# The MLP of a hybrid decoder layer: all of the up-projection first, the down-projection as one product by seven products of quarters

## The chip, the cores and the metric

The kernel is one program on one core of a Trainium2 chip. Its engines are TensorE (PE; its weight loads are listed as PEld), VectorE (DVE), ScalarE (ACT), GpSimd (POOL) and SyncE (SP), which here issues nearly all DMAs. They run their instruction lists in order and wait for one another by semaphores. The metric is the device time of one execution in microseconds, as the median of several runs. A difference of about 0.2% can be told from none.

## The reference, cut to what matters

```python
D_MODEL = 1024; SEQ = 1024; D_FF = 4 * D_MODEL; N_META = 16

def reference(...):
    h = concatenate([meta_tokens, x])                      # 1040 rows
    mix = hybrid_mixer(rmsnorm(h, norm_mix_pre), ...)      # attention beside a state space model
    h = h + rmsnorm(mix, norm_mix_post)
    f = square(relu(rmsnorm(h, norm_mlp_pre) @ w_mlp_up)) @ w_mlp_down
    h = h + rmsnorm(f, norm_mlp_post)
    return h[:, N_META:]
```

Only the line with `f` and what follows it is touched: for 1024 rows, an up-projection 1024 x 1024 by 1024 x 4096, ReLU and square, and a down-projection 1024 x 4096 by 4096 x 1024. Everything is float32. The kernel multiplies in a format with a shorter mantissa: each operand is split into a high half (a rounded copy) and a low half (what the copy leaves), and a product takes three passes: high x high, high x low, low x high (`PASSES`).

## The kernel before

Phases follow one another in each engine's list: `phase_norm`, `phase_project`, `phase_attend`, `phase_rest`. The last holds the end of the mixer and the MLP. The transposed, normalised rows stand in `hmT` (128 partitions x 8 blocks x 1024 rows, as `HM` high and low). A matmul has 128 contraction rows, 128 output partitions and 512 columns, and writes one of the 8 PSUM banks (`ps`).

**First 512 hidden columns.** `up_bank` (L2780) makes 8 banks of 24 matmuls; banks 4 to 7 need all rows. `high` and `square` make ReLU and square, the high half `f1hi` and the low half `f1lo`. `down_first` (L2794) multiplies them by `w_mlp_down` in 192 matmuls into `acc`, the float32 sums of the output in SBUF. Beside it VectorE makes the tables below.

**The other 3584 columns** go in 14 groups of 256 (`FIRST_SUB` to `SUBS - 1`, a hardware loop on each engine). The up-projection of a group is one level of Winograd's form of Strassen's product: with the weights in quarters A11, A12, A21, A22 and the rows in quarters B11 to B22, seven products of quarters do the work of eight. `PRODUCTS` = A11, S1, S2, S4, S3, A12, A22, where S1 = A21 + A22, S2 = S1 - A11, S3 = A11 - A21, S4 = A12 - S2, and the matching tables T1 to T4 are made once from `hmT`. The quarter A21 is loaded into the room of S3, and so called. `product` (L2814) takes 12 matmuls, 84 for the seven. Some products add to what a PSUM bank holds; three copies are set aside (`kept`, L3069) and added by VectorE (`total`, L3332).

For each group GpSimd (`up_quarters`, L2547 and L2551) scales the four loaded quarters by the norm's weights and makes the four sums; ScalarE rounds seven high halves (`weights_high`, L3064) and GpSimd makes seven low halves (L2569). Results get ReLU on ScalarE (L3082), square on VectorE (L3338), high half (L3084) and low half (L3344). Then `down_sub` (L2828) multiplies the group's 256 hidden columns by two blocks of 128 rows of `w_mlp_down` in 16 banks of 6 matmuls, and VectorE adds each bank to `acc` (`down_add`, L3304). In the last group the sums go the other way: `acc` is copied into PSUM and the matmuls add to it, two banks per tile of 128 rows, and each finished tile gets row statistics (L3128, L500 to L515), is scaled (L3508) and added to the output by a GpSimd DMA (L2587); the last tile goes by SyncE (L2488).

SyncE loads the quarters of the next group as soon as the product that uses the old one is done (`load_quarters`, L2467):

```python
sp.wait_ge(sem("v_up"), UP + of_sub(G - 1, 7, PRODUCTS.index(q) + 1))
sp.dma_start(raw(q), up_q[G, e, i]).then_inc(sem("x_quarters"), 16)
```

and GpSimd starts a group when all four are there (`pool.wait_ge(sem("x_quarters"), of_sub(G, 64, 64))`).

Of the kernel before, what the change touches and what calls it, by code (L numbers as in the profile page):

```python
# [14 lines left out]
F32 = mybir.dt.float32  # L15
# [81 lines left out]


# [4 lines left out]
def setup(nc, io):  # L103
# [38 lines left out]
    k.d_mix = dr("d_mix", (SEQ, D), F32)  # L142
    k.blocks = []
# [402 lines left out]
u_landed0 u_landed1 u_landed2 u_landed3 s_bT_in s_cT_in s_z_in s_bt_in s_xh_in0  # L546
""".split()
# [1563 lines left out]
DN = 2 * NT  # L2111
UP = 2 * FT


def phase_rest(k):
# [9 lines left out]
    f1, o = pair("f1", [P, FT, SEQ], o)  # L2125
    o_acc = o
    acc, o = m.at("acc", [P, NT, D], F32, o)
    relu, _ = m.at("relu", [P, 2, 512], F32, k.o_relu)
    slot = lambda n: O_RING + 4096 * n
    T1 = [x[:, 0:4, 512:1024] for x in HM]  # L2130
    T2, _ = pair("t2", [P, 4, 512], slot(0))
    T3, _ = pair("t3", [P, 4, 512], slot(4))
    T4, _ = pair("t4", [P, 4, 512], slot(8))

    def plain(name, shape, o):
        a, o = m.at(name + "_a", shape, F32, o)
        b, o = m.at(name + "_b", shape, F32, o)
        return a, b

    ROOM = ((T1, [x[:, 0:4, 512:1024] for x in plain("hm", [P, KD, SEQ], O_R)]), (T2, plain("t2", [P, 4, 512], slot(0))),  # L2140
            (T3, plain("t3", [P, 4, 512], slot(4))), (T4, plain("t4", [P, 4, 512], slot(8))))
    mats, raws = {}, {}
    for name, o in (("A11", O_STAGE), ("A22", O_STAGE + 4096), ("S1", k.o_relu), ("A12", slot(12)), ("S2", slot(13)), ("S3", slot(14)), ("S4", slot(15))):
        mats[name], _ = pair("w" + name, [P, 4, P], o)
        raws[name] = plain("w" + name, [P, 4, P], o)[1]
# [1483 lines left out]
```

## Time and profile before

| | us |
|---|---|
| median of three runs | 1593.65 (1592.31 to 1594.42) |
| span of the profiled execution, first to last instruction | 1591.2 |
| median less that span | 2.45 |
| start of the first MLP matmul | 918.6 |
| start of the first group of 256 | 1008.3 |
| end of the last matmul | 1580.8 |

The profile is one execution. A matmul's entry runs from its start to its modelled end, and the next starts before that end; the distance from one to the next is read from how many stand in how many microseconds of the chain of waits. A group of instructions is named by its line, engine and operation, then what it writes and reads, the shape, count, busy time, mean ns of one, and the idle time before them with its releaser.

### The profile page before, as it was taken

Reading aid. Unit: us, or ns where it says so; the run is one execution under the profiler, and the core shown is the slowest. Engines: PE = TensorE matmul, PEld = TensorE weight load, DVE = VectorE, ACT = ScalarE, POOL = GpSimd, SP = SyncE. Lnnn points to the kernel's source line nnn. Section 1 sums busy time; section 2 is a strip of 40 time slices with the busy share of each in tenths; the row PEclk is TensorE's granted clock in tenths of the full one; section 3 lists DMA queues with packets and bytes.
Section 4 is the critical chain, followed back from the end, with each engine's and each line's share of the span. In section 5 each row is a group of like instructions: output and inputs, shape, how many; then the busy total and the mean of one; then the engine's idle time right before and its main releaser. Section 6 shows DMA issues by size and latency. Waiting matters only on the chain.

```text
span 1591.2 us, 23529 instructions
## 1 busy us (share of the span) xinstructions
PE 1570.3 (99%) x8143; PEld 1350.8 (85%) x8143; DVE 942.5 (59%) x1596; ACT 619.3 (39%) x1188; POOL 815.2 (51%) x772
## 2 busy tenths in 40 slices
PE   9999999999999999999999999999999999999997
PEld 8999998878888898788887888888888888888886
DVE  5857525267767768677788758744444444444446
ACT  5322211245444445566664442333332222232235
POOL 7534453164776548843332341755555555555552
PEclk9999999999999999999999999999999999999999
DMA  6454512235555454798977620111111111111115
GB/s 213 110 153 124 156 54 73 64 102 171 177 161 167 135 169 142 275 332 312 350 266 260 229 93 14 53 53 53 53 52 47 53 48 51 52 47 53 53 59 120
DMA packets 180264, 204.77 MB, mean 129 GB/s; under 512 B 16344, under 2 KB 143168, under 8 KB 180192
## 3 DMA queue, kind: packets, MB, share of 16 engines
q1 hardware_dynamic: 179184, 200.17, 39.0%
q0 software_dynamic: 1008, 3.67, 1.3%
q8 instruction: 41, 0.67, 0.2%
q14 instruction: 31, 0.25, 0.1%
HBM read 134.49 MB, written 69.30 MB: 128 GB/s over the span
## 4 chain that ended last, share of the span: by engine, by line
PE 89%; DVE 4%; POOL 2%; DMA 2%; ACT 1%; issue 1%; SPq 0%; DVEq 0%; ACTq 0%; POOLq 0%
PE ps L2828 18%; PE ps L2814 17%; PE ps L809 7%; PE ps L868 6%; PE ps L2749 4%; PE ps L2673 4%; PE ps L1783 4%; PE ps L2780 3%; PE ps L2794 3%; PE ps L1752 2%; PE ps L1769 2%; PE ps L824 2%; PE ps L840 2%; PE ps L1700 2%; PE ps L1722 2%; PE ps L453 1%
## 5 line engine op out<-in xcount | busy, mean ns | idle before, releaser
L3304 DVE TENSOR_TENSOR acc<-ps,acc 128x512 f32<-128x512 f32 x208 | 142.3, 690 | 114.9 <-PE ps L2828 114.9
L173 POOL TENSOR_TENSOR ring<-stage,zero 128x512 fp32r<-128x512 f32 (+2 forms) x83 | 91.9, 1107 | 181.0 <-DMA stage<-w_in 48.4
L2828 PE MATMUL ps<-wdhi,fshi 128*128 128x512 f32 x416 | 161.8, 389 | 0.0
L2828 PE MATMUL ps<-wdlo,fshi 128*128 128x512 f32 x416 | 161.8, 389 | 0.0
L2828 PE MATMUL ps<-wdhi,fslo 128*128 128x512 f32 x416 | 161.8, 389 | 0.0
L2575 POOL TENSOR_TENSOR wdlo<-wd_b,wdhi 128x512 fp32r<-128x512 f32 x56 | 70.7, 1297 | 141.6 <-ACT wdhi L3074 141.6
L3332 DVE TENSOR_TENSOR ps<-ps,fs_b 128x512 f32<-128x512 f32 x42 | 29.3, 699 | 149.9 <-PE ps L2814 149.9
L175 POOL TENSOR_TENSOR ring<-stage,ring 128x512 fp32r<-128x512 f32 (+2 forms) x83 | 110.9, 1336 | 6.5
L2673 PE MATMUL ps<-ring,s_aT 128*128 128x512 f32 x384 | 96.8, 397 | 0.7 <-issue 0.4
L3069 ACT ACTIVATE fs_b<-ps 128x512 f32<-128x512 f32 x42 | 25.2, 599 | 184.3 <-PE ps L2814 184.3
L809 PE MATMUL ps<-hThi,ring 128*128 128x346 f32 (+1 forms) x480 | 94.4, 325 | 0.0
L2828 PEld LDWEIGHTS ps<-wdhi,fshi 128*128 128x128 f32 x416 | 78.1, 188 | 16.3
L2828 PEld LDWEIGHTS ps<-wdhi,fslo 128*128 128x128 f32 x416 | 78.1, 188 | 16.2
L2828 PEld LDWEIGHTS ps<-wdlo,fshi 128*128 128x128 f32 x416 | 78.1, 188 | 16.1
L2673 PEld LDWEIGHTS ps<-ring,s_aT 128*128 128x128 f32 x384 | 70.3, 188 | 16.4 <-issue 1.4
L2749 PE MATMUL ps<-ring,s_aT 128*128 128x512 f32 x336 | 80.7, 397 | 0.9 <-DVE ring L3191 0.5
L868 PE MATMUL ps<-hThi,ring 128*128 128x512 f32 x256 | 80.4, 394 | 0.8 <-DVE dt L1135 0.8
L2547 POOL TENSOR_TENSOR wS_b<-wS_b,par 128x512 f32<-128x512 f32 x14 | 15.3, 1090 | 128.7 <-DMA wA_b<-w_mlp_up 128.7
L809 PEld LDWEIGHTS ps<-hThi,ring 128*128 128x128 f32 x480 | 78.8, 189 | 0.2
L2749 PEld LDWEIGHTS ps<-ring,s_aT 128*128 128x128 f32 x336 | 62.2, 188 | 16.3 <-DVE ring L3191 1.1
L2498 POOL TENSOR_TENSOR s_y<-s_y,s_off 128x512 f32<-128x512 f32 x16 | 21.8, 1362 | 89.8 <-DVE s_y L3162 89.8
L1877 ACT ACTIVATE pThi<-ps 128x512 fp32r<-128x512 f32 (+3 forms) x112 | 51.3, 507 | 34.1 <-PE ps L1769 34.1
(502 smaller groups left out, 4590.8 us busy)
## 6 DMA issues: line engine op xcount, KB each, us to landing
wd_b<-w_mlp_down SPq DMA_DIRECT2D x28, 512.0 KB, 3.9
wA_b<-w_mlp_up SPq DMA_DIRECT2D x42, 256.0 KB, 2.7
stage<-w_in SPq DMA_DIRECT2D x40, 256.0 KB, 2.7
stage<-w_out SPq DMA_DIRECT2D x28, 256.0 KB, 3.9
xt<-x SPq DMA_DIRECT2D x8, 512.0 KB, 7.5
d_xT<-xdT SPq DMA_DIRECT2D x8, 512.0 KB, 3.3
d_x<-x_tok SPq DMA_DIRECT2D x8, 512.0 KB, 4.6
d_zT<-zs SPq DMA_DIRECT2D x16, 256.0 KB, 2.3
```

Source lines behind the costliest of these rows:

```text
L173: pool.tensor_tensor(hi, src, k.zero[:, 0:1].broadcast_to([P, width]), ALU.add).then_inc(k.sem(fam + "_hi"), 1)
L175: pool.tensor_tensor(lo, src, hi.bitcast(F32), ALU.subtract).then_inc(k.sem(fam + "_cut"), 1)
L809: mm = pe.matmul(ps[:, base + q, 0:w], W[a][:, (8 * c + kk) % RING, P * j:P * j + P], hT[b][:, kk, c0:c0 + w], start=(kk == 0 and (a, b) = ...
L868: mm = pe.matmul(ps[:, g % 4, :], W[a][:, (8 * c + kk) % RING, P * j:P * j + P], hT[b][:, kk, c0:c0 + 512], start=(kk == 0 and (a, b) == ( ...
L1783: mm = pe.matmul(ps[:, bank, c0:512], v[a][:, u, vt, :], pT[b][:, j + 1, c0:512], start=(j < 0 and (a, b) == (0, 0)), stop=(j == last and ...
L1877: act.activation(pT[0][:, p0:p0 + np_, P * (b % 4):P * (b % 4) + P], ps[:, turn_bank(b, i, more), 0:P * np_].rearrange("p (a b) -> p a b", ...
L2575: pool.tensor_tensor(half(wd[1][:, j, :], c), half(wd_plain[:, j, :], c), half(wd[0][:, j, :], c).bitcast(F32), ALU.subtract).then_inc(sem ...
L2673: mm = pe.matmul(ps[:, MIX, :], aT[a][:, (t + 1) % 2, kk, :], W[b][:, KD * c + kk, :], start=(nth == 0 and (a, b) == (0, 0)), stop=(nth == ...
L2749: mm = pe.matmul(ps[:, unit_banks(i)[g], :], s[a][:, kk, :], W[b][:, KD * c + kk, :], start=(kk == 4 * g and (a, b) == (0, 0)), stop=(kk = ...
L2814: mm = pe.matmul(bank, mats[q][a][:, kk, :], MOVING[q][b][:, kk, :], start=(fresh and kk == 0 and (a, b) == (0, 0)), stop=(last and kk == ...
L2828: mm = pe.matmul(ps[:, 2 + n % 4, :], fs[a][:, j, P * t:P * t + P], half(wd[b][:, j, :], c), start=(j == 0 and a == 0 and b == 0), stop=(j ...
L3304: dve.tensor_tensor(part, ps[:, 2 + n % 4, :], part, ALU.add).then_inc(sem("v_added"), 1)
```

## The change

All of the up-projection now comes first. The first 512 columns are followed at once by the 14 groups, written out 14 times in place of the loop (`STEPS = 14`; i counts them). The weight tiles are double (`mats[i % 2]`), low halves are shared out (A11, S1, S2, S4 on GpSimd; S3, A12, A22 on VectorE), and a step uses PSUM banks 0 to 3 or 4 to 7 in turn. The results f stay whole in float32: ReLU and square go to eight tiles in `fa` (`fb` for one of the first two groups), viewed as quarters A11 to A22 of f by pairs of 128 hidden columns, and four sums of them (S1 to S4) are made too. Seven tiles of 256 KB per pair are stored to DRAM (`d_f`).

Then the whole down-projection, 1024 x 4096 by 4096 x 1024, is one product of the same form: seven products of quarters, each over 16 pairs, accumulated in four PSUM banks (`TOP` 0 to 3, `LOW` 4 to 7) by 12 matmuls per pair. For each of the 112 (product, pair) places a ring of 8 slots holds a tile of f and a tile of `w_mlp_down` (or of its sums T1 to T4, which GpSimd makes), loaded by SyncE when the slot's last use is over, rounded by ScalarE and completed by VectorE. Two products' banks are copied out and added between products. The last eight pairs are walked tile by tile, so that the rows' statistics can follow.

```diff
-        def down_first():
-            ... 16 banks x 4 blocks x 3 passes
-        def down_sub(G):
-            ... 16 banks x 2 blocks x 3 passes, added to acc
+        def down_tile(q, t, fresh, last):
+            p = q // PAIRS
+            base = LOW if p in (1, 3, 5) else TOP
+            for a, b in PASSES:
+                mm = pe.matmul(ps[:, base + t, :], F_AT[q % SLOTS][a][:, P * t:P * t + P], W_AT[q % SLOTS][b][:, :],
+                               start=(fresh and (a, b) == (0, 0)), stop=(last and a == 1), skip_group_check=True)
+            return mm
...
+        for i in range(STEPS):
             for n in range(7):
-                product(G, n)
-            down_sub(G)
+                product(i, n)
+        down_products()
```

SyncE, one step (i + 2 is the step that is loaded for):

```diff
+            if more:
+                load_quarter(i + 2, "S3")
+            sp.wait_ge(sem("v_sq"), done + 2)
+            store_tile(g, "A22", ftile("A22"))
+            sp.wait_ge(sem("f_sum"), done + 1)
+            store_tile(g, "S1", ftile("S1"))
+            if more:
+                load_quarter(i + 2, "A12")
+            sp.wait_ge(sem("v_sq"), done + 3)
+            store_tile(g, "A11", ftile("A11"))
+            for u, q in ((1, "S2"), (2, "S3")):
+                sp.wait_ge(sem("f_sum"), done + u + 1)
+                store_tile(g, q, ftile(q))
+            if more:
+                load_quarter(i + 2, "A22")
```

GpSimd, ahead of step 0 and per step; ScalarE per step; TensorE's wait ahead of A22:

```diff
+        pool.wait_ge(sem("m_hn"), NT)
+        for n in HEAD_USE[:-1]:
+            pool.sem_clear(sem(n))
+        weights(0)
+        first_sums(fb, 6, 0)
+        first_sums(fa, 8, 4)
+        for i in range(1, STEPS):
+            weights(i)
...
+            pool.wait_ge(sem(f"x_q{i % 2}"), 64 * (i // 2) + 64)
...
+            if i + 1 < STEPS:
+                weights_high(i + 1, HIGHS[:4])
+            relu(i, 0)
+            if i + 1 < STEPS:
+                weights_high(i + 1, HIGHS[4:])
+            for n in range(1, 4):
+                relu(i, n)
...
+                pe.wait_ge(sem("x_sum"), 3 * i + 2)
```

ScalarE, ahead of the steps (`HIGHS` = A11, S1, S2, S3, A12, S4, A22; `high_tile` makes high halves of `hmT`):

```diff
-        high(0, 1, True)
+        first_relu(1)
         high_tile(NT - 2)
-        high(0, 2, True)
+        weights_high(0, HIGHS)
+        first_relu(2)
         high_tile(NT - 1)
```

Two places in the built programs. SyncE, the loop over the groups before; raws are named by quarter, `wd` is `w_mlp_down`:

```order
L2467 DMA wA11_b_195<-w_mlp_up 128x4x128
L2466 REGISTER_ALU
L2467 ISA
L2467 DMA wS3_b_215<-w_mlp_up 128x4x128
L2467 ISA
L2467 DMA wA12_b_207<-w_mlp_up 128x4x128
L2466 REGISTER_ALU
L2467 ISA
L2467 DMA wA22_b_199<-w_mlp_up 128x4x128
```

and after, one step:

```order
L2479 DMA rA11_1_219<-w_mlp_up 128x4x128
L2479 DMA rS3_1_223<-w_mlp_up 128x4x128
L2482 DMA d_f<-fa_226 128x512 x2
L2479 DMA rA12_1_220<-w_mlp_up 128x4x128
L2482 DMA d_f<-fa_226 128x512 x3
L2479 DMA rA22_1_225<-w_mlp_up 128x4x128
L2482 DMA d_f<-fa_226 128x512 x2
```

The loads of A12 and A22 now stand behind stores of f's tiles, and so behind the squares and sums that those stores wait for.

VectorE, one group of the loop before (up to the additions to `acc`):

```order
L3332 TENSOR_TENSOR ps<-ps,fs_b 128x512
L3344 TENSOR_TENSOR fslo<-ps,fshi 128x512
L3338 TENSOR_TENSOR ps<-ps,fs_a 128x512
L3344 TENSOR_TENSOR fslo<-ps,fshi 128x512
L3338 TENSOR_TENSOR ps<-ps,fs_a 128x512
L3344 TENSOR_TENSOR fslo<-ps,fshi 128x512
L3304 TENSOR_TENSOR acc<-ps,acc 128x512 x16
```

and after, one step (L3474 `total`, L3480 `squared`, L3489 the sums of f, L3467 low halves of the next step's weights):

```order
L3474 TENSOR_TENSOR ps<-ps,f_kept 128x512
L3480 TENSOR_TENSOR fa<-ps,fa 128x512
L3467 TENSOR_TENSOR wS_0lo<-rS_0_214,wS_0hi 128x512
L3474 TENSOR_TENSOR ps<-ps,f_kept 128x512
L3480 TENSOR_TENSOR fa<-ps,fa 128x512
L3489 TENSOR_TENSOR fa<-fa 128x512
L3467 TENSOR_TENSOR wA_0lo<-rA_0_212,wA_0hi 128x512
L3474 TENSOR_TENSOR ps<-ps,f_kept 128x512
L3480 TENSOR_TENSOR fa<-ps,fa 128x512
L3489 TENSOR_TENSOR fa<-fa 128x512 x2
L3467 TENSOR_TENSOR wA_0lo<-rA_0_217,wA_0hi 128x512
```

Totals, squares and sums of this step now alternate with low halves of the next step's weights; the 16 additions to `acc` are gone, and seven of the operations have both inputs in SBUF.

## Rows read from the trace of the kernel before

**Rows 1.** The page, busy us of each engine (share of the span) and instructions.
```profile
PE 1570.3 (99%) x8143; PEld 1350.8 (85%) x8143; DVE 942.5 (59%) x1596; ACT 619.3 (39%) x1188; POOL 815.2 (51%) x772
```
**Rows 2.** Chain of waits, 930 to 1110 us: start, length, what.
```profile
930.61 5.54 PE ps L2780 x24
...
937.02 27.72 PE ps L2780 x120
...
1049.31 19.13 PE ps L2814 x84
1068.44 21.76 PE ps L2828 x96
```
**Rows 3.** The page, costliest groups: busy us, mean ns.
```profile
L2828 PE MATMUL ps<-wdhi,fshi 128*128 128x512 f32 x416 | 161.8, 389 | 0.0
```
**Rows 4.** Timeline of GpSimd in the loop: start, length, what, idle before.
```profile
1071.35 1.04 POOL L2547 TENSOR_TENSOR wS_b<-wS_b,par 128x512 f32<-128x512 f32 x1 [7.09 <-DMA wA_b<-w_mlp_up]
...
1079.57 1.29 POOL L2551 TENSOR_TENSOR wS_b<-wA_b,wS_b 128x512 f32<-128x512 f32 x1
```
**Rows 5.** Timeline of ScalarE in the loop.
```profile
1081.43 0.61 ACT L3064 ACTIVATE wS4hi<-wS_b 128x512 fp32r<-128x512 f32 x1
1081.96 0.62 ACT L3064 ACTIVATE wS3hi<-wS_b 128x512 fp32r<-128x512 f32 x1
```
**Rows 6.** Groups by line and form.
```profile
L3082 ACT ACTIVATE fs_a<-ps 128x512 f32<-128x512 f32 x48 | 28.8, 599 | 29.9 <-DVE ps L3332 29.7
...
L3338 DVE TENSOR_TENSOR ps<-ps,fs_a 128x512 f32<-128x512 f32 x48 | 33.6, 700 | 9.9 <-ACT fs_a L3082 8.0
...
L3174 DVE TENSOR_TENSOR s_gTlo<-s_y,s_gThi 128x512 fp32r<-128x512 f32 x16 | 11.1, 696 | 0.0
```
**Rows 7.** DMA issues: count, KB each, median us from issue to landing.
```profile
wA_b<-w_mlp_up SPq DMA_DIRECT2D x42, 256.0 KB, 2.7
```
**Rows 8.** Timeline of GpSimd and VectorE, 1009 to 1018 us.
```profile
1009.11 2.27 POOL L2569 TENSOR_TENSOR wS3lo<-wS_b,wS3hi 128x512 fp32r<-128x512 f32 x1
...
1010.27 2.20 DVE L3315 TENSOR_TENSOR t_b<-t2hi,t2lo 128x1024 f32<-128x1024 f32 x1
...
1013.57 2.28 POOL L2569 TENSOR_TENSOR wA22lo<-wA_b,wA22hi 128x512 fp32r<-128x512 f32 x1
...
1016.97 1.23 DVE L3315 TENSOR_TENSOR t_b<-t2hi,t2lo 128x1024 f32<-128x1024 f32 x1
1018.23 1.23 DVE L3315 TENSOR_TENSOR t_b<-t_a,t_b 128x1024 f32<-128x1024 f32 x1
```
**Rows 9.** Timeline of VectorE and GpSimd, 804 to 810 us.
```profile
804.67 4.80 DVE L3191 SCALAR_TENSOR_TENSOR ring<-stage,cols,ring 128x512 fp32r<-128x512 f32 x4
...
804.72 1.86 POOL L2498 TENSOR_TENSOR s_y<-s_y,s_off 128x512 f32<-128x512 f32 x1 [3.83 <-DVE s_y L3162]
806.66 1.61 POOL L2501 TENSOR_TENSOR s_y<-s_y,s_z 128x512 f32<-128x512 f32 x1
```
**Rows 10.** Timeline of ScalarE: the last scaled row tile.
```profile
930.13 1.15 ACT L2995 ACTIVATE m_hn<-m_h,stat 128x1024 f32<-128x1024 f32 x1 [1.00 <-DVE stat L515]
```
**Rows 11.** One line's instructions: GpSimd's semaphore clears, ns min/median/max, first and last start.
```profile
L1638 POOLq EVENT_SEMAPHORE_RANGE_CLEAR  x108: 44/44/48, 440.7 to 448.5; - x108
```
**Rows 12.** Windows: length, busy of each engine, TensorE's granted clock, DMA share, GB/s.
```profile
1583.00:1584.00 1.00, 0.00 (x0) 0.00 (x0) 0.90 (x5) 0.00 (x0) 0.41 (x1) 0.91 0.96 176
1584.00:1585.00 1.00, 0.00 (x0) 0.00 (x0) 0.93 (x3) 0.00 (x0) 0.00 (x0) 0.50 1.13 225
```
**Rows 13.** Timeline of TensorE: the trace's first matmuls and its last.
```profile
1.50 6.19 PE L459 MATMUL ps<-hTlo 128*128 128x512 f32 x15 [1.50 <-DVE hTlo L400]
...
8.22 2.11 PE L459 MATMUL ps<-hTlo 128*128 128x512 f32 x8
...
1580.45 0.39 PE L2862 MATMUL ps<-wdhi,fslo 128*128 128x512 f32 x1
```
**Rows 14.** Window with the densest transfers.
```profile
780.00:800.00 20.00, 20.00 (x114) 17.21 (x113) 15.08 (x24) 12.73 (x30) 5.21 (x5) 1.00 1.04 402
```

More of the change, by code:

```diff
@@ L96 @@
 O_KRO = 171424
+F_TILES = ("A11", "A12", "A21", "A22", "S1", "S2", "S3", "S4")
+F_KEPT = ("A11", "A12", "A22", "S1", "S2", "S3", "S4")
+PAIRS = DFF // (2 * P)
 class K:
@@ L2124, in phase_rest @@
     o_f1 = o
[L2125 to L2128, printed above, removed]
+    o_acc = o_f1 + 8 * SEQ * 4
     slot = lambda n: O_RING + 4096 * n
[L2130 to L2138 removed]
@@ L2140, in phase_rest @@
[L2140 to L2145, printed above, removed]
@@ new lines, in phase_rest @@
+    mats = [{q: pair(f"w{q}_{u}", [P, 4, P], x)[0] for q, x in O_MATS[u].items()} for u in range(2)]
+    raws = [{q: plain(f"r{q}_{u}", [P, 4, P], x + 2048) for q, x in O_MATS[u].items()} for u in range(2)]
+    o_mats_end = o_acc + 7 * 4096
+    O_FA, O_FB = o_f1 + 8 * 2048, o_f1
+    fa, fb = plain("fa", [P, 8, 512], O_FA), plain("fb", [P, 8, 512], O_FB)
+    kept_at = plain("f_kept", [P, 3, 512], O_FB)
+    o_set0 = slot(12)
+    O_F = [o_set0, o_set0 + 4096, o_set0 + 8192, O_FB + 6144, slot(0), slot(1), slot(3), slot(5)]
@@ L2482, in on_sync @@
+        sp.wait_ge(sem("v_cut"), HALF - EARLY)
+        load_quarter(0, "A11")
+        load_quarter(0, "A22")
+        sp.wait_ge(sem("m_mm"), len(UNITS))
+        load_quarter(0, "S3")
+        load_quarter(0, "A12")
+        store_first(0, 6)
+        store_sums(1, 0)
+        sp.wait_ge(sem("v_up"), UP)
         for u in range(2):
             sp.wait_ge(sem(f"m_sent{u}"), 16 * NT // 2)
-        sp.dma_start(e_h[:, :], rows(io["out"][0], TILES[LAST])).then_inc(sem("m_h_in0"), 16)
-        for c in range(2):
-            t = TILES[LAST]
-            sp.wait_ge(sem("e_half"), c + 1)
-            sp.dma_start(half(rows(io["out"][0], t), c), half(acc[:, t, :], c)).then_inc(sem("m_sent0"), 16)
@@ L2490, in on_sync @@
+        for c in (1, 0):
+            sp.wait_ge(sem("e_half"), 2 - c)
+            sp.dma_start(half(rows(io["out"][0], LAST), c), c_low[:, 3, c, :]).then_inc(sem("m_sent0"), 16)
+        sp.wait_ge(sem("e_sent"), 16 * LAST)
         sp.wait_ge(sem("m_sent0"), 16 * NT // 2 + 32)
@@ new lines, in up_sub @@
+        def up_sub(i):
+            more = i + 1 < STEPS
+            total(i, 0)
+            squared(i, 0)
+            if more:
+                weight_low(i + 1, "S3")
+            total(i, 1)
+            squared(i, 1)
+            summed_tile(i, 0)
+            if more:
+                weight_low(i + 1, "A12")
+            total(i, 2)
+            squared(i, 2)
+            summed_tile(i, 1)
+            summed_tile(i, 2)
+            if more:
+                weight_low(i + 1, "A22")
+            squared(i, 3)
+            summed_tile(i, 3)
@@ L3521, in on_vector @@
-        dve.wait_ge(sem("e_w_in"), 16)
-        last_v(0)
-        for i in range(PLAIN):
-            last_r(i)
-            last_scale(i)
-            last_v(i + 1)
-        last_weighted()
-        last_r(LAST)
-        last_sum()
+        first_square(3)
+        dve.wait_ge(sem("m_lo"), 2 * NT)
+        table_step(0)
+        table_step(1)
+        for q in ("S3", "A12", "A22"):
+            weight_low(0, q)
+        table_step(2)
+        first_square(4)
+        table_step(3)
+        table_step(4)
```

855 lines of the change are left out of this document (446 added, 409 removed).

## The prediction

> **What bounds the kernel now.** The page's busy shares come first: TensorE is busy 99% of the span, no other engine over 59% [rows 1]. In the chain of waits, nothing but matmul lines stands between 937 us and the last 50 us, and the MLP loop repeats without a gap: 84 up-projection matmuls in 19.13 us, 96 down-projection matmuls in 21.76 us [rows 2]. So a matmul of 128x512 costs 19.13/84 = 0.228 or 21.76/96 = 0.2267 us. The 389 ns in the costliest groups [rows 3] are one matmul from start to end while the next is already under way; whoever multiplies by 389 overstates every matmul saved by 1.7. Work of the other engines in the loop is free as long as it fits beside 40.89 us of matmuls per group of 256 hidden columns.
>
> **What is removed.** Before, the down-projection has 192 matmuls for the first 512 columns and 14 x 96 behind them, 1536. After, it has 7 products x 16 pairs x 4 tiles x 3 passes = 1344. The 192 saved are worth 192 x 0.2267 = 43.5 us, and that is all TensorE can gain. (Seven of the 14 S1 weight tiles move to an address where matmuls are 0.09 us per step quicker: 0.6 us, from 19.13 against 84 x 0.2267 = 19.04.) With no new wait the span would be 1591.2 - 44.1 = 1547 us.
>
> **What loses its cover.** The up steps now follow one another with only 84 matmuls, 19.1 us, each, where the same weight work on GpSimd, ScalarE, VectorE and SyncE had 40.9 us. I follow one loop that does not pass TensorE at all. In step i, GpSimd prepares the weights of step i+1. Its start waits for all four loads of that step. The last of these, A22, stands on SyncE behind the store of f's S3, which waits for VectorE's sum S3 of the step before. VectorE makes that sum behind the rounding of A12, which needs the weights that GpSimd is preparing. Counted from GpSimd's start at 0:
> - eight scalings and sums end at 9.5 (1071.35 to 1080.86 in [rows 4]);
> - ScalarE's high halves of A12, S4 and A22 start 0.53 apart [rows 5], so the ReLU of the second result starts at 9.5 + 0.05 + 3 x 0.53 = 11.15 and is 0.60 long [rows 6]: 11.75;
> - VectorE: square 0.70, sum S1 0.70 (two inputs in SBUF) [rows 6], then the low half of A12 and the total, which overlap their forerunner by 0.07 each, 0.63 apiece: 14.4;
> - ReLU 0.60, square 0.70, sums S2 and S3, 1.33: 17.05;
> - SyncE: the store and the load are issued in about 0.5, and the load lands 2.75 later (it was issued at the product's end, 1068.44 + 0.15; GpSimd starts at 1071.35 [rows 2, 4]; the median landing is 2.7 [rows 7]): 20.35.
>
> The period is thus 20.35 us even if nobody disturbs anybody, against 19.1 of matmuls. Now the sharing. GpSimd's 1.29 us operation takes 2.27, and VectorE's 1.22 us operation 2.20, when both run on SBUF operands at once [rows 8]; VectorE's operations that read PSUM keep 0.70 over the whole trace [rows 6]. Four short VectorE operations beside two of GpSimd took 4.80 us, 1.2 each [rows 9]. In the loop VectorE's low half of S3 meets GpSimd's last sum (GpSimd 0.5 later), and sum S1 and the low half of A12 meet GpSimd's four low halves (0.55 each, at most 1.1). That gives 20.35 + 0.5 + 1.1 = 21.95; three 256 KB stores lie before the load in its queue, for which I add 0.25 (bounds 0 and 0.6). I take **22.2 us**, with 20.35 and 23.5 as the ends. The lower end needs no sharing at all, against [rows 8, 9]; the upper has every exposed operation at the full 1.29 behind GpSimd.
>
> The Trainium skill, "SBUF — State Buffer", section "SBUF: two separate sides", says that a GpSimd operation and a VectorE operation with two SBUF inputs take the shared port pair as an exclusive lock, and that whichever starts first holds it while the other fully blocks. By that rule each of the two exposed VectorE operations could wait a whole GpSimd operation, and the period would come out at about 23.4, 12 x 1.2 = 14 us more than my sum. The rows [rows 8] show both slowed rather than one blocked, 2.25 us for a pair of 2.5 us of work, so they decide for 22.2.
>
> **The way into the loop.** Bank 4 of the up-projection starts at 942.56 (937.02 + 5.54, [rows 2]). It needs the last tile of hmT. ScalarE now makes that tile's high half behind seven weight roundings, which wait for GpSimd's scalings of step 0; these wait for the last scaled row (930.13 + 1.15 [rows 10]) and 37 semaphore clears of 0.073 us (108 stand from 440.7 to 448.5 [rows 11]), 2.7 us: start 934.1. Scalings 9.5, three roundings, ReLU and two high halves 3.4, and the last low half 0.9: 947.9. TensorE waits 5.3 us. VectorE then makes the tables that the first down-projection used to cover: 16 half tables at 1.24 [rows 8], three low halves and four squares, four of the 16 beside GpSimd's sums S1 to S4 of f at 2.25 instead of 1.24. The tables end at 976.1, T1's halves at 979.7; product S1 would have started at 967.5 + 5.3 = 972.8 and waits 6.9. GpSimd's next four sums, beside the low halves of T2 and T3, end at 989.4, and only there does the loop start. In step 0 product A22 waits for it as in every step, until 989.4 + 1.3 (T4's low halves) + 11.1.
>
> **The way out.** GpSimd's start for step 13 is 990.7 + 12 x 22.2 = 1257.1. A22 of step 12 starts 11.1 later, when the second total is in PSUM (high half of S3 at 7.8, ReLU 8.3, square 9.0, low half of S3 in contention 10.4, total 11.1); A22 takes 2.73, step 13 takes 19.04: 1290.0. Down needs the last ReLU, square, sum S4 and the first pair's four roundings: 3.3 us. The clock stood at the 2.4 GHz level for 3.0 us after the last matmul and then at 1.2 [rows 12, 13], so a wait of this length may lower it; a restart like the one at the trace's start (15 matmuls in 6.19 us, later 8 in 2.11 [rows 13]) costs 2.8, of which I take half, 1.5. Then 1344 x 0.2267 = 304.7. The last eight pairs are walked tile by tile, so TensorE wants the 112th pair 4.8 us after its slot came free; load, sum, two roundings take 6.6, more behind VectorE's additions: 3 us (bounds 1.5 and 5). The end: PSUM row square half as wide, then the same chain: 9.6 us against 1591.2 - 1580.84 = 10.4 [rows 13].
> Sum: 1290.0 + 3.3 + 1.5 + 304.7 + 3 + 9.6 = **1612.1 us of span**. The median stands 2.45 us above the profiled span (1593.65 against 1591.2): **1614.5 us**, 1.3% slower.
>
> **What the down stage must supply.** Per pair TensorE has 12 x 0.2267 = 2.72 us. ScalarE: two copies, 1.06 at their spacing [rows 5]. VectorE 1.24 for two low halves and, in four of seven products, GpSimd 1.29, together 2.53. VectorE and GpSimd together did 3 x 1.22 and 3 x 1.29 us of such work, 7.5, in the 6.7 from 1009.1 to 1015.8 [rows 8], so it fits, with 7% to spare. Loads: 512 KB per pair is 193 GB/s; in the first 16 pairs 1 MB, 385 GB/s, against 402 seen [rows 14]. Even at 308 GB/s it would fall 11 us behind in 16 pairs, within the eight slots' 21.8 less some 8 us of preparation. I charge nothing.
>
> **Rivals.**
> - *No sharing (faster).* If VectorE and GpSimd did not slow each other, the period is 20.35 and the loop starts 8.8 earlier: 1614.5 - 12 x 1.85 - 8.8 = 1583.5 us. The change pays from a period below about 20.5. Against it: [rows 8, 9]. Chance 9%.
> - *TensorE stays the bound.* Every chain hides: 1547 + 2.45 = 1549.5 us; with the way in and out alone paid, 1577. The undisturbed 20.35 speaks against it. 4%.
> - *The down stage starves.* If a pair with a sum takes 3.0 us (GpSimd 1.86 [rows 9] and 1.14 of VectorE's 1.24 after it), 64 pairs lose 0.28 each: 18 us more, 1633 us. For it: 7% is little. 12%.
> - *The loop at 20.2 to 20.7*, within 0.2% of before, 1590.5 to 1596.8, about what a measurement of this kernel can tell from no change: 5%.
> - *The forecast*, period 21 to 23.5: 1600 to 1630 us. 70%.
>
> The range 1594 to 1632 leaves out the first two rivals and the upper part of the starving case, about 2 in 10. Slower by over 0.2%: 70 + 12 = 82%; within: 5%; faster: 9 + 4 = 13%.
>
> **What would show it.** Right: in the chain of waits the up steps repeat every 22 us, TensorE idle some 3 us before each A22 product and released by VectorE's total; GpSimd's first scaling released by the A22 load; the matmuls still 0.2267 apart; the down stage near 305 us without a gap. Wrong: steps 19.1 us long (the loop hides), TensorE waits inside the down stage, or loads that land later than 4 us.

## The result, and the profile after

The changed kernel takes 1622.3 us (median of 4 runs, 1620.32 to 1622.92) against 1593.0 us for the kernel before (4 runs, 1592.31 to 1594.42): ratio 1.0178, interval 1.0164 to 1.0193. The profiled execution has a span of 1621.1 us against 1591.2; the sum of the prediction was made for that span, and gave 1612.1.

The page's busy line and its clock row answer to [rows 1]:

```profile
PE 1550.1 (96%) x7951; PEld 1327.4 (82%) x7951; DVE 1037.5 (64%) x1617; ACT 683.0 (42%) x1329; POOL 823.3 (51%) x746
...
PEclk9999999999999999999999988999999999999999
```

TensorE has 192 matmuls fewer, as many as the diff takes away, but it waits, and in two of the forty slices the mean granted clock fell below 90% of the full 2.4 GHz level. Both slices lie in the up-projection's steps.

The chain of waits of one up step (start, length, what) answers to the loop rows of [rows 2]; the matmul lines are gone from it:

```profile
1080.37 3.22 DMA rA<-w_mlp_up
...
1083.66 1.04 POOL rS L2640
...
1091.95 1.29 POOL rS L2644
...
1094.93 0.49 ACT fa L3198
...
1095.45 0.70 DVE fa L3480
...
1096.21 1.68 issue
1097.89 1.78 DVE wA_1lo L3467
1099.67 0.62 DVE ps L3474
...
1100.31 0.61 ACT fa L3198
...
1101.66 1.30 DVE fa L3489 x2
...
1102.98 0.32 SPq L2482
...
1103.35 3.21 DMA rA<-w_mlp_up
...
1106.62 1.04 POOL rS L2640
```

Read it as a ring: GpSimd starts the weights of the next step (1083.66), ScalarE's second ReLU stands behind its roundings, VectorE makes the sum S1 of f (shown as 1.68 of "issue" here, 1.79 on VectorE's own timeline below), the low half of A12, the total; then come the third ReLU, its square and the sums S2 and S3, SyncE's store of S3 (L2482), the load of A22 for the step after next, and GpSimd again at 1106.62. Ten such periods lie between 1037.89 and 1267.82: 22.99 us each on average, where TensorE has 19.04 us of matmuls.

VectorE's and GpSimd's timelines at the same place (start, length, what) show where most of the excess is:

```profile
1093.19 1.73 POOL L2660 TENSOR_TENSOR wA_1lo<-rA,wA_1hi 128x512 fp32r<-128x512 f32 x1
1094.87 4.24 POOL L2660 TENSOR_TENSOR wS_1lo<-rS,wS_1hi 128x512 fp32r<-128x512 f32 x3
...
1096.17 1.79 DVE L3489 TENSOR_TENSOR fa<-fa 128x512 f32<-128x512 f32 x1
1097.89 1.78 DVE L3467 TENSOR_TENSOR wA_1lo<-rA,wA_1hi 128x512 fp32r<-128x512 f32 x1
1099.59 0.69 DVE L3474 TENSOR_TENSOR ps<-ps,f_kept 128x512 f32<-128x512 f32 x1
```

While GpSimd makes its four low halves, VectorE's two operations with both inputs in SBUF take 1.8 us each; the total behind them, with an input in PSUM, takes its usual 0.69.

TensorE's timeline one step later shows its side: a wait before product A22, released by the total (L3474), and then matmuls 0.43 us apart instead of 0.2267, the 1.2 GHz level:

```profile
1113.46 0.39 PE L2926 MATMUL ps<-hmThi,wA_1lo 128*128 128x512 f32 x1
1117.47 0.76 PE L2926 MATMUL ps<-t4hi,wA_1hi 128*128 128x512 f32 x1 [3.62 <-DVE ps L3474]
1118.03 0.63 PE L2926 MATMUL ps<-t4lo,wA_1hi 128*128 128x512 f32 x1
```

In the step shown before it the wait was 1.93 us and the matmuls stayed 0.23 apart. Of the eleven steps 2 to 12, this holds for three; in the other eight some six to eight matmuls behind the wait are 0.43 apart. The slow matmuls cost nothing here, since TensorE is not on the ring; they only hide part of its waiting.

**The ledger.** The span of the changed kernel in the pieces of the forecast:

| piece | forecast | measured |
|---|---|---|
| until GpSimd starts the weights of step 1 | 989.4 | 989.73 |
| from there to its start for step 13 (12 periods) | 267.7 | 278.09 |
| from there to the first matmul of the down stage | 36.2 | 36.33 |
| down stage to its last matmul (1.5 + 304.7 + 3) | 309.2 | 308.29 |
| the end | 9.6 | 8.66 |
| span | 1612.1 | 1621.1 |

The 44 us that were to be saved, and the 30 that were lost beyond them, went into two places. S1 of step 0 starts at 980.28, where from bank 4's old start (942.56) matmuls without a wait would have reached it at 967.4: 13 us. From there to the down stage TensorE has 14 x 19.04 less A11's 2.7 = 263.8 us of matmuls and took 323.9: 60 us. The down stage took 3.6 us more than 1344 x 0.2267: seven of its first matmuls are 0.43 apart, which costs 1.7 with those beside them, and before its last 75 matmuls TensorE waited 1.50.

### The profile page after: what moved, and what is told of

Same layout as the page of the kernel before. It is cut to its first block, busy times and chain, and to the rows that moved or that the text cites. A ratio compares the mean times of both kernels' runs of the same rounds, so it can differ in the third digit from the quotient of the medians.

```text
span 1621.1 us, 22591 instructions
## 1 busy us (share of the span) xinstructions
PE 1550.1 (96%) x7951; PEld 1327.4 (82%) x7951; DVE 1037.5 (64%) x1617; ACT 683.0 (42%) x1329; POOL 823.3 (51%) x746
## 3 DMA queue, kind: packets, MB, share of 16 engines
q0 software_dynamic: 1008, 3.67, 1.2%
## 4 chain that ended last, share of the span: by engine, by line
PE 67%; POOL 11%; DVE 9%; DMA 6%; ACT 3%; issue 3%; SPq 1%; DVEq 0%; POOLq 0%; ACTq 0%
PE ps L2935 19%; PE ps L825 7%; PE ps L884 6%; POOL rS L2644 4%; PE ps L2798 4%; PE ps L1799 3%; DMA rA<-w_mlp_up 3%; POOL rA L2640 3%; PE ps L2874 2%; PE ps L1785 2%; PE ps L1768 2%; PE ps L840 2%; PE ps L856 2%; PE ps L1716 2%; PE ps L1738 2%
## 5 line engine op out<-in xcount | busy, mean ns | idle before, releaser
L2935 PE MATMUL ps<-dw_hi,df_hi 128*128 128x512 f32 x448 | 175.1, 391 | 5.0 <-DVE dw_lo L3601 5.0
L2935 PE MATMUL ps<-dw_hi,df_lo 128*128 128x512 f32 x448 | 175.0, 391 | 0.0
L2935 PE MATMUL ps<-dw_lo,df_hi 128*128 128x512 f32 x448 | 174.9, 390 | 0.0
L3596 DVE TENSOR_TENSOR df_lo<-df_raw,df_hi 128x512 fp32r<-128x512 f32 x112 | 120.6, 1077 | 46.4 <-ACT df_hi L3235 46.1
L2935 PEld LDWEIGHTS ps<-dw_hi,df_hi 128*128 128x128 f32 x448 | 84.5, 189 | 23.3 <-issue 3.8
L3601 DVE TENSOR_TENSOR dw_lo<-dw_raw,dw_hi 128x512 fp32r<-128x512 f32 x96 | 78.8, 821 | 37.9 <-ACT dw_hi L3244 21.5
L3235 ACT ACTIVATE df_hi<-df_raw 128x512 fp32r<-128x512 f32 x112 | 70.2, 627 | 75.5 <-DMA df_raw<-d_f 75.4
L2935 PEld LDWEIGHTS ps<-dw_hi,df_lo 128*128 128x128 f32 x448 | 84.4, 188 | 17.7
L2935 PEld LDWEIGHTS ps<-dw_lo,df_hi 128*128 128x128 f32 x448 | 84.5, 189 | 17.4
L3480 DVE TENSOR_TENSOR fa<-ps,fa 128x512 f32<-128x512 f32 x56 | 38.6, 689 | 86.2 <-ACT fa L3198 86.2
L3244 ACT ACTIVATE dw_hi<-dw_raw 128x512 fp32r<-128x512 f32 x96 | 60.6, 632 | 69.6 <-POOL dw_raw L2698 24.3
L3474 DVE TENSOR_TENSOR ps<-ps,f_kept 128x512 f32<-128x512 f32 x42 | 29.0, 691 | 63.4 <-PE ps L2926 63.4
```

The lines of the kernel that those rows point to most:

```text
L2935: mm = pe.matmul(ps[:, base + t, :], F_AT[q % SLOTS][a][:, P * t:P * t + P], W_AT[q % SLOTS][b][:, :], start=(fresh and (a, b) == (0, 0)), ...
L3235: act.activation(F_AT[s][0][:, :], F_RAW[s][:, :], ACT.Copy).then_inc(sem("d_fhi"), 1)
L3596: dve.tensor_tensor(F_AT[s][1][:, :], F_RAW[s][:, :], F_AT[s][0][:, :].bitcast(F32), ALU.subtract).then_inc(sem("d_flo"), 1)
L3601: dve.tensor_tensor(W_AT[s][1][:, :], src, W_AT[s][0][:, :].bitcast(F32), ALU.subtract).then_inc(sem("d_wlo"), 1)
```

## Experiments

All kernels are changes to the changed kernel, timed beside the kernel before on the same chip; a ratio is the kernel's time to that of the kernel before. "Period" is the mean distance of GpSimd's starts on a step's weights, over ten steps, from step 3 to step 13.

| kernel | span | median | ratio (interval) | period |
|---|---|---|---|---|
| the changed kernel | 1621.1 | 1622.3 | 1.0178 (1.0164 to 1.0193) | 22.99 |
| e1_load_early | 1583.9 | 1585.7 | 0.9957 (0.9943 to 0.9971) | 19.89 |
| e2_high_first | 1622.0 | 1623.6 | 1.0182 (1.0165 to 1.0199) | 22.97 |
| e3_acts_lows | 1598.2 | 1597.2 | 1.0018 (1.0008 to 1.0028) | 20.74 |
| e4_both | 1581.6 | 1583.8 | 0.9934 (0.9917 to 0.9950) | 19.88 |
| e5_loads_first | 1574.7 | 1578.5 | 0.9911 (0.9894 to 0.9927) | 19.15 |
| e6_entry | 1620.3 | 1622.3 | 1.0180 (1.0163 to 1.0197) | 23.02 |
| e7_exit | 1624.7 | 1625.6 | 1.0200 (1.0183 to 1.0217) | 22.91 |
| e8_three | 1578.1 | 1579.8 | 0.9920 (0.9902 to 0.9937) | 19.21 |
| e9_exit_later | 1568.6 | 1571.5 | 0.9865 (0.9849 to 0.9882) | 19.14 |
| e10_exit_tail | 1569.7 | 1574.1 | 0.9879 (0.9862 to 0.9895) | 19.16 |
| e11_sum_psum | 1597.9 | 1602.0 | 1.0056 (1.0039 to 1.0073) | 21.38 |
| e12_all_ends | 1568.8 | 1570.7 | 0.9858 (0.9842 to 0.9875) | 19.18 |

### The ring through SyncE's queue: e1_load_early, e5_loads_first

```diff
                 load_quarter(i + 2, "A12")
+            if more:
+                load_quarter(i + 2, "A22")
             sp.wait_ge(sem("v_sq"), done + 3)
             store_tile(g, "A11", ftile("A11"))
             for u, q in ((1, "S2"), (2, "S3")):
                 ...
-            if more:
-                load_quarter(i + 2, "A22")
```

> Only SyncE's order is changed: the load of A22 of step i+2 is issued right behind that of A12, ahead of the stores of f's A11, S2 and S3; its own wait (the A22 product of step i) is kept. Theory (the loop is closed by the place of this load in SyncE's queue): the load is issued some 4.5 us earlier in each step, GpSimd no longer waits for it beyond the end of the products, and the period falls from 22.99 to 19.1 to 19.6 us, TensorE's own time; 12 steps give 41 to 47 us, the span 1574 to 1580. Rival (VectorE and GpSimd, which slow each other, hold the loop by the second total, at GpSimd's start plus 11.1, then product A22, then the load: 11.1 + 2.7 + 3.3 plus the place behind the store of S1): the period stays at 20.5 or more, the span at 1591 or more.

One load, moved ahead of three stores in a queue and with its own wait kept, takes 37.2 us off the span: the ring runs where the forecast said it did, and with the period at 19.89 (19.86 over the eleven from step 2) this kernel is faster than the one before. It did not reach 19.1. The chain of waits of this kernel names what is next:

```profile
1101.49 0.70 DVE fa L3480
...
1102.21 1.80 DVE fa L3489
...
1104.03 0.34 SPq L2482
...
1104.41 0.43 SPq L2479
...
1104.89 3.38 DMA rA<-w_mlp_up
...
1108.34 1.55 POOL rS L2640
```

The same ring, only shorter: it now leaves VectorE at the sum S1, whose store (L2482) stands in front of the loads of A12 and A22 (L2479). The rival was right in that something of a ring stays, and wrong in its size. So the next kernel puts the loads of S3, A12 and A22 ahead of all stores of the step.

> Only SyncE's order, one step further than the load moved alone: the loads of S3, A12 and A22 of step i+2 all stand ahead of step i's stores of f (each keeps its wait for its product). With A22's load moved alone the period was 19.86 us and its chain ran through VectorE's sum S1, its store and the load of A12. Theory (what is left of the loop is that store): the load of A22 now waits for product A22 alone, GpSimd starts 3.4 to 4 us after that product's end, the second total is ready 15 us after it, 1 us before TensorE wants it: period 19.1 to 19.4, span 1573 to 1579. Rival (sharing: GpSimd's first scalings meet VectorE's sums S2 and S3 and the low half of A22, 1.5 instead of 1.04 us each): the period stays at 19.8, the span at 1584.

The period is 19.15 us and the chain of waits has nothing but matmuls in the loop, here over 21 us:

```profile
1120.85 21.34 PE ps L2924 x94
```

TensorE is the bound again. The span is 1574.7, within the 1573 to 1579 expected, and the rival (sharing keeps 19.8) fell. In all it is 46.4 us of span by the order of a few DMA issues alone. The twelve periods together are 47.1 us shorter (231.0 against 278.1); the rest nearly cancels.

### What sharing costs: e3_acts_lows, e11_sum_psum

The forecast's period was 22.2, the measured one 22.99. The disputed term is what VectorE's two exposed operations lose beside GpSimd. First GpSimd's low halves are taken out:

```diff
-            for q in ("A11", "S1", "S2", "S4"):
+            for q in ("A11", "S1", "S2", "S4") if i == 0 else ():
                 pool.wait_ge(sem("x_hi"), 7 * i + HIGHS.index(q) + 1)
...
+            relu(i, 1)
+            if i + 1 < STEPS:
+                for q in ("A11", "S1", "S2", "S4"):
+                    act.activation(mats[(i + 1) % 2][q][1][:, :, :], raws[(i + 1) % 2][q][:, :, :], ACT.Copy)...
```

> From step 1 on, GpSimd's four low halves (of A11, S1, S2 and S4) are left out; ScalarE copies the raw weights into their place behind its second ReLU, so the values of these four low halves are not the difference they should be, and GpSimd is idle while VectorE makes the sum S1 and the low half of A12. The loads stay where they are. Theory (sharing with GpSimd doubles these two VectorE operations, 1.79 and 1.78 us instead of 0.70 and 0.63): both are 0.6 to 0.7 us again and the period falls by 2.2 us to 20.8, the span by 26 us to 1595. Rival (something else than GpSimd makes them long, the writes of ScalarE or transfers): they stay near 1.8 us and the span at 1621. If sharing cost only the 1.1 us of the forecast, the period would be 21.9 and the span 1608.

VectorE's timeline in this kernel:

```profile
1109.63 0.69 DVE L3493 TENSOR_TENSOR fa<-fa 128x512 f32<-128x512 f32 x1
1110.24 0.69 DVE L3471 TENSOR_TENSOR wA_0lo<-rA,wA_0hi 128x512 fp32r<-128x512 f32 x1
```

Both are 0.69 us, and the period is 20.74, 2.25 less, as the theory said and not the 1.1 of the forecast. At the start of step 13 this kernel is 25.6 us ahead, at the end 22.9; 1.3 us of that are lost in the down stage, where it runs at the lower clock from the first matmul (0.77 us) and for longer than the changed kernel (first matmul 0.47), and 1.4 behind the last matmul. The number also fits the break-even of the prediction, a period of about 20.5: at 20.74 the whole kernel is still 0.2% behind the one before.

The second kernel leaves GpSimd alone and gives VectorE's sum S1 one operand from PSUM (the bank that the square has just read):

```diff
-            dve.tensor_tensor(ftile(dst), ftile(a), ftile(b), op)...
+            dve.tensor_tensor(ftile(dst), sub_bank(i, Y) if dst == "S1" else ftile(a), ftile(b), op)...
```

> The changed kernel, but VectorE's sum S1 of f reads its first operand from the PSUM bank that the square has just read, not from SBUF (so S1, S2 and S4 of f are other values than they should be); nothing else moves. Theory (VectorE and GpSimd shut each other out only where VectorE's operation has both inputs in SBUF; an operation waits for the other engine's whole one): the sum takes 0.70 us again instead of 1.79, the low half of A12 behind it still 1.78, the period falls from 22.99 to 21.9 and the span by 13 us to 1608. Rival (any VectorE operation beside GpSimd is slowed, the squares and totals only never met one): the sum stays at 1.8 and the span at 1621.

```profile
1108.33 0.69 DVE L3489 TENSOR_TENSOR fa<-ps,fa 128x512 f32<-128x512 f32 x1
1108.93 1.18 DVE L3467 TENSOR_TENSOR wA_0lo<-rA,wA_0hi 128x512 fp32r<-128x512 f32 x1
```

With an operand in PSUM the sum takes 0.69 us beside the same GpSimd work. The low half of A12 behind it waits too, but only 0.5 us instead of 1.1, since it now comes at another moment of GpSimd's operation; the period fell by 1.6, more than the 1.1 expected, and the span by 23 us instead of 13 (20 us of it in the twelve periods). The theory's kind of operation is right; that the second one would still pay its full 1.1 was wrong. That fits a wait for what is left of the other engine's operation, whose size depends on where in that operation VectorE arrives; the trace shows it at these places only.

A place in e6_entry (below) shows the same from the other side. VectorE runs two-input operations back to back, and one GpSimd addition of usually 1.29 us stands through all of them:

```profile
964.62 5.58 POOL L2667 TENSOR_TENSOR fb<-fb 128x512 f32<-128x512 f32 x1 [9.85 <-DVE fb L3438]
...
964.47 2.34 DVE L3455 TENSOR_TENSOR t_a<-t_b,t_c 128x1024 f32<-128x1024 f32 x2
966.74 2.35 DVE L3455 TENSOR_TENSOR t_c<-hmThi,hmTlo 128x1024 f32<-128x1024 f32 x2
969.01 0.68 DVE L3438 TENSOR_TENSOR fa<-ps,fa 128x512 f32<-128x512 f32 x1
```

VectorE keeps its 1.17 us per operation, and GpSimd ends at 970.2, 1.2 us after VectorE came to an operation that reads PSUM. This is blocking, not a shared rate. The Trainium skill, "SBUF — State Buffer", section "SBUF: two separate sides", states it as an exclusive lock on the shared port pair, with the other engine fully blocked, between a VectorE operation with two SBUF inputs and a GpSimd operation that reads SBUF. The trace agrees: 5.58 us for GpSimd's 1.29.

### The way in: e2_high_first, e4_both, e6_entry

```diff
         high_tile(NT - 2)
-        weights_high(0, HIGHS)
         first_relu(2)
         high_tile(NT - 1)
+        weights_high(0, HIGHS)
```

> Only ScalarE's order is changed: the high half of the last tile of hmT stands ahead of the seven roundings of step 0's weights, not behind them. Theory: TensorE's wait of 8.1 us before the up-projection's bank 4 goes, VectorE's tables begin some 10 us earlier but beside GpSimd's scalings, the loop starts at 975 to 980 instead of 989.7, the period stays 23.0, and the span falls by 10 to 15 us to 1606 to 1611. Rival (the tables on VectorE, slowed by GpSimd, set the entry anyway): product S1 still waits until about 978, the span falls by under 5 us.

TensorE's wait before bank 4 went, and nothing else: S1 of step 0 then waited 10.4 us, and the span is 1622.0, no difference that can be told. The rival was right. The loop started 1.9 us earlier, but 1.8 of that stand already at GpSimd's start on step 0's weights, which this edit does not touch and where a load landed sooner:

```profile
931.80 5.95 DMA rA<-w_mlp_up
...
937.81 1.04 POOL rS L2640
```

This is the changed kernel; here the load was issued at 931.19 and took 4.79 us. From that start to GpSimd's start on step 1 it is 51.9 us in the changed kernel and in six others with the same way in (e1, e5, e9 to e12; in e3 and e7, which have it too, 53.0 and 53.4), and 51.8 here. One reason why nothing came of it was an oversight in the edit: VectorE's square of the fourth result stands in front of its tables, and that result's ReLU had stayed behind the roundings. The next kernel moves that ReLU (`first_relu(3)`) ahead of the roundings as well.

> Only ScalarE's order: the last tile's high half and the fourth ReLU of the first up-projection both stand ahead of the roundings of step 0's weights. With the high half alone moved, TensorE's wait before bank 4 went but VectorE stood until 947.8 in front of its tables behind the square of that ReLU. Theory: VectorE begins the tables at 944, their end moves from 975.5 to about 971, the loop starts at 985 instead of 989.7 and the span falls by 4 to 5 us to 1616 or 1617. Rival (the tables, slowed beside GpSimd's scalings, give it back): under 2 us, as with the high half alone.

Again the rival: 1620.3. VectorE now begins its tables at 944.75, 7 us earlier than in the changed kernel, but beside GpSimd's low halves:

```profile
944.75 4.42 DVE L3455 TENSOR_TENSOR t_a<-hmThi,hmTlo 128x1024 f32<-128x1024 f32 x2
949.09 4.54 DVE L3455 TENSOR_TENSOR t_b<-hmThi,hmTlo 128x1024 f32<-128x1024 f32 x2
...
956.46 2.35 DVE L3455 TENSOR_TENSOR t_c<-hmThi,hmTlo 128x1024 f32<-128x1024 f32 x2
```

Two steps of the tables take 4.4 and 4.5 us instead of 2.35, and the tables end at 973.5 instead of 975.5. The loop starts 2.1 us earlier, 1.5 of them again by GpSimd's start on step 0: from there it is 51.3 us, 0.6 less than in the changed kernel. So 7 us at the start of the tables bought 0.6. In this kernel's chain of waits VectorE's work stands without a gap from 944.8 to 973.5: the time that TensorE waited before bank 4 was given back behind it.

> Both changes of order together (A22's load ahead of the stores of A11, S2 and S3; the last tile's high half ahead of the weights' roundings). Theory: the two savings are in different stages and add up: 45 and 12 us, span 1562 to 1570, faster than the kernel before by 1.3 to 1.8%. Rival: once TensorE is the bound, a late start of the loop is caught up in it, so that the way in is worth nothing more: the same time as with the load alone.

e4_both is 2.3 us of span better than the load alone (1581.6 against 1583.9), 1.9 us in the medians. Its loop starts 1.1 us earlier, 0.9 of them by GpSimd's start on step 0. So the savings don't get in each other's way, but that the entry is worth even 2 us is not shown, and 12 it is not.

### The way out: e7_exit, e8_three, e9_exit_later

```diff
+            if i == STEPS - 1:          # ScalarE, ahead of step 13's first ReLU; VectorE likewise
+                for q in range(4):
+                    down_high(q)
             relu(i, 0)
```

> ScalarE's and VectorE's roundings of the first four pairs of the down-projection stand at the head of step 13 instead of behind its last ReLU, square and sums; the loads were already issued then. Theory (the way out was only the order of these two engines): TensorE goes from the last A22 product straight into the down stage, 3.5 us of waiting and 1.7 us of the lower clock behind it go, the span falls by 5 us to 1616. Rival: the roundings delay step 13's totals, so that as much is lost before its product A22; span 1619 to 1622.

The rival was right, and dearer than I gave it: 1624.7. The first pair's load was not issued by then: it stands in SyncE's queue behind the last stores of step 12, one of which waits for a sum that VectorE starts at 1287.41, and goes out at 1288.98. ScalarE gets it at 1292.09, and the eight low halves hold VectorE's first total of step 13 until 1299.33. TensorE then goes through product A22 and into the down stage with matmuls 0.43 us apart:

```profile
1302.18 0.77 PE L2926 MATMUL ps<-t4hi,wA_1hi 128*128 128x512 f32 x1 [3.77 <-DVE ps L3479]
1302.75 0.63 PE L2926 MATMUL ps<-t4lo,wA_1hi 128*128 128x512 f32 x1
...
1307.44 0.63 PE L2935 MATMUL ps<-dw_hi,df_hi 128*128 128x512 f32 x1
```

> The three orders together: the loads first, the last tile's high half and the fourth ReLU ahead of the weights' roundings, the first four pairs prepared at the head of step 13. Theory: the savings lie in different stages and add: 45 + 4 + 5 us from 1621, span 1564 to 1570, 1.4 to 1.8% faster than the kernel before. Rival: the loads alone are worth 37 us as in the earlier run, the entry nothing: 1579.

e8_three holds the same mistake and shows it under a loop bound by TensorE: it waits 4.71 us before step 13's A22, and the kernel is 3.4 us of span slower than e5_loads_first. Its 1578.1 lies by the number that the rival gave, but not for the rival's reason: the loads were worth 46 us, the entry 0.6 at its start, and this exit took back more than that.

Only two pairs, and behind the second ReLU (ScalarE) and the second and third square (VectorE):

```diff
+            relu(i, 1)
+            if i == STEPS - 1:
+                act.wait_ge(sem("fresh"), 2)
+                down_high(0)
+                down_high(1)
+            relu(i, 2)
```

> The loads first (span 1574.7 alone), and in step 13 the roundings of the first two pairs of the down-projection stand behind the second ReLU (ScalarE) and behind the second and third square (VectorE), no longer behind the last sum, and not at the head of the step, where their late loads had delayed its totals. Theory (the way out is the order of these two engines, and the earlier try lost only by its place): TensorE goes straight from the last A22 product into the down stage; 3.5 us of waiting and 1.5 to 1.7 us of the lower clock go, span 1569 to 1571. Rival: the third total is again made later than A12's product ends, or pair 2 comes late; 1573 or more.

1568.6, 6.1 us less than e5_loads_first. The 3.45 us of waiting before the down stage and some 1.7 us of the lower clock behind it are gone (the prediction had charged 3.3 and 1.5), so the way out was the order of two engines. Part of this comes back before the last pair, where TensorE now waits 1.96 us instead of 1.60 and eight matmuls behind it are 0.43 apart; its last matmul ends 3.2 us earlier than in e5. The other 2.9 us lie behind that matmul, in the stores of the end (7.0 us against 9.8). With 0.9865 this kernel is clearly faster than the one before.

### The end: e10_exit_tail, and the first step: e12_all_ends

```diff
-                for g in range(PAIRS - SLOTS if last else PAIRS):
+                for g in range(PAIRS - 6 if last else PAIRS):
...
-                for q in range(ALL - SLOTS, ALL):
+                for q in range(ALL - 6, ALL):
```

> As the kernel with the loads first and the first two pairs prepared early, and the last product is walked tile by tile over its last six pairs instead of eight. Theory (TensorE wants the last pair 4.8 us after its slot came free, and its load, sum and roundings take 6.6 or more): with six pairs it is wanted 5.4 + 3.4 = 8.8 us after, so the wait of 3.5 us before the last 75 matmuls goes and the span falls by 3 to 4 us, to 1566 or 1567. Rival (VectorE's additions and row scalings of the end, 14.5 us from the last low half, become the bound, since TensorE finishes earlier behind it): under 1 us.

The wait that this edit aims at stands in the chain of waits of the changed kernel: the load for pair 111, GpSimd's sum, then the roundings, and TensorE at this pair 5.9 us after the load's start. TensorE had other pairs' matmuls for most of that time and stood idle for 1.50 us; 3.5 us, the expectation's number, is what it waited before the down stage.

```profile
1304.15 284.75 PE ps L2935 x1248
...
1589.28 2.90 DMA dw_raw<-w_mlp_down
...
1592.24 1.38 POOL dw_raw L2706
...
1595.15 17.30 PE ps L2935 x75
```

It went (in e9_exit_later it was 1.96 us and the slow matmuls behind it), and TensorE's last matmul ends at 1558.2 against 1561.6. But the span did not follow (1569.7 against 1568.6). VectorE too is done 3.4 us earlier than there. GpSimd issues the output's seven accumulating transfers (3.67 MB) from 1546.3 on, no earlier than in e9_exit_later (1545.9), and from 1554 to 1564 they run at 207 to 213 GB/s, as windows show for this kernel (length, busy times, clock, DMA share, GB/s):

```profile
1558.00:1560.00 2.00, 0.18 (x1) 0.00 (x0) 0.99 (x5) 0.89 (x3) 0.86 (x1) 1.00 1.05 207
...
1562.00:1564.00 2.00, 0.00 (x0) 0.00 (x0) 0.00 (x0) 0.00 (x0) 0.00 (x0) 0.74 1.04 207
```

The last two plain stores, 256 KB each, take 6.9 us to land here and 2.6 in e9_exit_later. So the end seems to be bound by these transfers, a rival that I had not on my list. This is read from the traces; no run changes the transfers alone.

> As the kernel with the loads first, the first two pairs early and the last six pairs tile by tile; in step 0 alone, ScalarE's first two ReLUs stand ahead of its roundings of step 1's weights, and VectorE's second total and square ahead of the low half of S3. Theory (the wait of 7.0 us before A22 of step 0 comes from the second total standing behind step 1's weights, which GpSimd starts late): the wait and 1.9 us of the lower clock behind it go, GpSimd starts step 2's weights 7 to 8 us earlier, the span falls by 7 to 9 us to 1558 to 1560. Rival (step 1's low halves, made by GpSimd until 1002, are wanted by then): TensorE waits at A11 or S1 of step 1 instead and the gain is under 3 us.

The wait before A22 of step 0 fell from 6.6 to 0.22 us, and TensorE's timeline shows it again 7.6 us later, before A11 of step 1, released by GpSimd's low half (L2658):

```profile
994.02 0.47 PE L2924 MATMUL ps<-t4hi,wA_0hi 128*128 128x512 f32 x1 [0.22 <-DVE ps L3483]
...
1001.65 0.79 PE L2924 MATMUL ps<-hmThi,wA_1hi 128*128 128x512 f32 x1 [4.67 <-POOL wA_1lo L2658]
```

The rival was right: the span is 1568.8 against 1569.7 in e10_exit_tail, and TensorE's last matmul ends 0.2 us earlier. (The medians are 3.4 us apart, with intervals that overlap.) What holds the first steps is that GpSimd begins step 1's weights at 988.

## Why the prediction came out as it did

- **The mechanism** was right: a ring of 22 to 23 us that doesn't pass TensorE, closed by the place of A22's load behind the store of S3 (e1 shows it by moving this load alone), the product A22 released by VectorE's total, GpSimd released by the load. One sign came only in part: the matmuls were to stay 0.2267 apart, and in eight of eleven steps some of product A22's are 0.43 apart, at no cost to the ring.
- **The term that was too small** is the sharing in the period. I took 0.5 for the low half of S3 and at most 1.1 together for the sum S1 and the low half of A12. Measured: the first costs nothing that is exposed (the square behind it waits for ScalarE anyway), the two others 1.09 and 1.10 over 0.70 and 0.68, 2.2 together. I read [rows 8], 2.27 beside 2.20, as two operations that slow each other; they are two that wait for each other by turns, and then an exposed one can pay the other's whole length. The rule of the Trainium skill ("SBUF — State Buffer", section "SBUF: two separate sides") that the prediction weighed and set aside gave 23.4, an estimate. The trace gave 22.99, between it and my 22.2 and nearer to the rule, and the kind of the delay, blocking by turns, is the rule's.
- **The load** cost 3.65 us from the last sum to GpSimd's start, 3.55 in the forecast. The first two periods were 24.77 and 23.39: GpSimd's first two scalings met VectorE's table halves (1.98 and 1.99 instead of 1.04), for which 1.3 was charged, and one load landed later. Together 10 x 0.79 + 2.6 + 1.2 - 1.3 = 10.4 us, the whole difference of that row of the ledger.
- **The way in** was right in its sum (989.4 and 989.73), but by luck: two errors cancel. The sum had no term for the load of step 0's last quarter, which landed 5.95 us after its issue, so GpSimd began at 937.8 and not 934.1, and bank 4 waited until 951.43 (947.9 forecast). In return VectorE's tables, with the squares and low halves among them, took 24.2 us instead of 28.2. The forecast charged them 4 x 1.01 for sharing with GpSimd's sums of f, but there GpSimd was mostly the one held (one addition of 5.62 us) and VectorE lost 1.3; and a half table took 1.17, not 1.24. TensorE's two waits, 5.3 and 6.9 in the forecast, were 8.1 and 1.4. The late load did matter: the chain of waits of the changed kernel runs through it, and in six of the seven kernels with the same way in where GpSimd began earlier (934.8 to 936.6), the loop started at 986.7 to 988.1; in the seventh, e7, at 990.0.
- **The way out and the down stage** were right: 36.3 against 36.2, and 308.3 against 309.2. The rival of a starving down stage fell: 1248 matmuls stand in the chain without a gap but for the last pair's. Inside the down stage the lower clock cost 1.7 us (1.5 forecast) and the wait before the last pair 1.5 (3 forecast).
- **The end** was 8.66 (9.6), and the median stands 1.2 us above the profiled span, not 2.45; these two took back 2 us of the 10.4.
- **The rivals**: "no sharing" would have given 1583.5. e3, which takes the sharing away only at the exposed place of the loop, measured 1597. Its period is 20.74 and not 20.35, which is 4.7 us over twelve periods, and it doesn't start the loop the 8.8 us earlier that the rival claimed; no run took the sharing out of the way in. "TensorE stays the bound, with the way in and out alone paid" was put at 1577; e5, which makes TensorE the bound, measured 1578.5.

## What to carry to other kernels

When work is taken from the bounding engine, follow every loop-carried chain that does not pass it, through the queue order of the DMA issuer too: a load whose own wait is long over can be held by a store that stands ahead of it. Moving three loads ahead of the stores turned a loss of 1.8% into a gain of 0.9%, and the order of two engines at the exit brought it to 1.35%. A wait that the trace shows in front of an engine is worth only what is left before the next one: of the four waits that were aimed at in the ends, three gave nothing or nearly nothing in the span. And before a microsecond or two is put down to an edit, look whether it stands in the trace already ahead of the place that the edit touches.

## What the runs showed of the hardware

- VectorE and GpSimd blocked one another here when VectorE had both inputs in SBUF: 0.69 us became 1.79 beside GpSimd (changed kernel), 0.69 again with one input in PSUM (e11_sum_psum) or with GpSimd idle (e3_acts_lows), and a GpSimd addition of 1.29 took 5.58 behind VectorE's operations in a row (e6_entry).
- The length of TensorE's wait did not settle at which level it ran behind it. After the same 3.45 us before the down stage it ran at 1.2 GHz from the first matmul (0.76 us, e5_loads_first and e3_acts_lows), fell to it after two matmuls at full clock (changed kernel), or stayed at full clock (e11_sum_psum). In the loop of the changed kernel it ran at the lower level at once after waits of 2.91 to 3.99 us, fell to it within 1.6 us after waits of 1.99 to 2.24, and stayed at full clock after 1.85 to 1.93.
- The output's accumulating transfers moved 207 to 213 GB/s with the DMA engines' share at 1.05, where the transfers of [rows 14] had reached 402 at 1.04. By an estimate from this rate, seven of 512 KB (3.67 MB) take 17 to 18 us.
